# Another order of the expert places, and idle products moved ahead of a loop

### What is the reference?

```
gates = softmax(top 4 of (h @ w_router + b_router))
for each expert e, on the tokens that chose it:
    gate, up = split(x @ w1[e] + b1[e])
    y = ((clip(up) + 1) * gate * sigmoid(1.702 * gate)) @ w2[e] + b2[e]
x = x + g2 * sum over the 4 experts of gate * y
```

### Which lines change?

The order of the ranks in `PLACES` is another one, and idle products are moved: five now stand directly behind the last down product, ahead of the register load and the loop, and two instead of six behind the second bias.

```
-PLACES = [0, 1, 16, 27, 15, 12, 29, 10, 18, 8, 11, 5, 3, ...]
+PLACES = [0, 1, 21, 3, 18, 29, 27, 2, 31, 5, 14, 20, 4, ...]
...
             down(NP - 1)
+            keep_on(5, 3)
...
             second_bias(2)
-            keep_on(6, 0)
+            keep_on(2, 0)
             turn_sum(0)
```

More of the change, by code:

```diff
@@ L35 @@
 GROUPS_OF = [2, 2] + [5] + [4] * 3 + [3] * 11 + [2] * 14 + [1]
-PLACES = [0, 1, 16, 27, 15, 12, 29, 10, 18, 8, 11, 5, 3, 17, 22, 21, 9, 28, 19, 7, 4, 30, 25, 13, 14, 24, 20, 2, 31, 6, 23, 26]
+PLACES = [0, 1, 21, 3, 18, 29, 27, 2, 31, 5, 14, 20, 4, 15, 11, 12, 10, 13, 19, 16, 28, 7, 26, 30, 6, 9, 22, 23, 25, 8, 24, 17]
 TG = 32
```

### What did one profiled run look like?

How to read it: one execution, slowest core, us unless ns; L and a number is a source line. 1 busy time by engine, 2 the same in 40 slices (tenths; PEclk the granted TensorE clock), 3 DMA queues, 4 the chain that set the end, 5 groups by cost and what they waited for, 6 DMA issues and landing times.

```text
span 1973.5 us, 37757 instructions
## 1 busy us (share of the span) xinstructions
PE 1914.9 (97%) x16221; PEld 1065.6 (54%) x16221; DVE 804.5 (41%) x1495; ACT 423.9 (21%) x914; POOL 236.0 (12%) x173
## 2 busy tenths in 40 slices
PE   8999999999999999999999899979999999999998
PEld 4455544344344334333434334335588888888887
DVE  5979875111111111111111011115567678654465
ACT  3323512111011101110101011102234444431102
POOL 0000000000000000000000000011343444360011
PEclk9999999999999999999999999989999999999999
DMA  8375788999999999999999999984121122122221
GB/s 343 120 279 200 282 327 315 420 419 420 420 419 420 420 401 421 419 420 420 420 419 419 421 377 380 421 351 189 65 90 67 69 76 80 67 86 86 86 86 64
DMA packets 103160, 552.85 MB, mean 280 GB/s; under 512 B 14224, under 2 KB 25232, under 8 KB 48208
## 3 DMA queue, kind: packets, MB, share of 16 engines
q1 hardware_dynamic: 81344, 516.84, 64.8%
q10 hardware_dynamic: 14592, 16.77, 2.4%
q0 software_dynamic: 7056, 16.79, 2.3%
HBM read 532.12 MB, written 26.08 MB: 283 GB/s over the span
## 4 chain that ended last, share of the span: by engine, by line
PE 76%; SPq 11%; DMA 9%; DVE 3%; issue 1%; ACT 0%; POOLq 0%; DVEq 0%; ACTq 0%
PE psum L1117 24%; PE psum L931 20%; SPq L470 10%; PE psum L939 10%; PE psum L600 7%; DMA arena<-in_w 5%; PE psum L1076 3%; DMA ring<-in_w 2%; DMA arena<-in_mod_slabs 1%; PE psum L1204 1%; PE psum L1223 1%; PE psum L924 1%; PE psum L909 1%; PE psum L947 1%; DMA h_rows<-ring 1%
## 5 line engine op out<-in xcount | busy, mean ns | idle before, releaser
L931 PE MATMUL psum<-arena,ring 128*32 128x512 f32 x3816 | 424.0, 593 | 7.6 <-DMA arena<-in_w 7.0
L931 PEld LDWEIGHTS psum<-arena,ring 128*32 128x32 f32 x3816 | 123.8, 110 | 286.4 <-issue 284.3
L2119 DVE TENSOR_SCALAR h_t<-psum 128x512 f32<-128x512 f32 (+3 forms) x33 | 27.4, 829 | 557.8 <-PE psum L931 557.8
L939 PE MATMUL psum<-arena,h_t 128*32 128x256 f32 x3696 | 212.1, 380 | 6.8 <-DMA arena<-in_w 6.8
L1463 ACT ACTIVATE ring<-psum,mods,gain 128x64 f32<-128x64 f32 (+3 forms) x264 | 85.4, 428 | 595.0 <-PE psum L909 595.0
L1117 PE MATMUL psum<-ring 128*128 128x256 f32 x768 | 171.1, 379 | 0.0
L939 PEld LDWEIGHTS psum<-arena,h_t 128*32 128x32 f32 x3696 | 114.9, 110 | 102.7 <-issue 17.9
L2437 POOL DMA_INDIRECT ring<-h_rows,row_i x33 | 32.7, 991 | 1136.4 <-PE psum L909 829.3
L1117 PEld LDWEIGHTS psum<-ring 128*128 128x128 f32 x768 | 145.8, 190 | 20.1 <-issue 0.3
L1117 PE MATMUL psum<-h_t,ring 128*128 128x256 f32 x672 | 154.3, 379 | 0.3 <-ACT arena L1537 0.3
L1117 PEld LDWEIGHTS psum<-h_t,ring 128*128 128x128 f32 x672 | 126.4, 190 | 23.8 <-issue 7.7
(11 more groups left out here) (483 smaller groups left out, 2175.1 us busy)
## 6 DMA issues: line engine op xcount, KB each, us to landing
arena<-in_w SPq DMA_DIRECT2D x272, 1024.0 KB, 27.2
ring<-in_w SPq DMA_DIRECT2D x90, 1024.0 KB, 27.1
ring<-in_pairs SPq DMA_DIRECT2D x40, 1024.0 KB, 4.8
work<-in_w SPq DMA_DIRECT2D x22, 1024.0 KB, 27.4
ring<-in_dot_slabs SPq DMA_DIRECT2D x40, 512.0 KB, 5.9
ring<-in_mod_slabs SPq DMA_DIRECT2D x6, 2048.0 KB, 11.6
ring<-in_proj_slabs SPq DMA_DIRECT2D x24, 512.0 KB, 4.1
y_rows<-arena SPq DMA_DIRECT2D x3, 3584.0 KB, 25.1
```

The lines of the kernel that those rows point to most:

```text
L931: mm = pe.matmul(psum[32 * j:32 * j + 32, g, :], x_e[:, c * tokens + g * TG:c * tokens + g * TG + TG], slot[s][:, j * S:(j + 1) * S], star ...
L939: mm = pe.matmul(psum[32 * j:32 * j + 32, 6 + g // 2, (g % 2) * 256:(g % 2) * 256 + 256], h_e[:, g * 256 + half * P + 32 * c:g * 256 + hal ...
L2119: dve.tensor_scalar(gate, psum[:, 0:groups, 0:256], LIMIT, None, ALU.min).then_inc(sem("gate clipped"), 1)
```

### What were the times without the change?

| what | value |
|---|---|
| median of three runs | 1975.48 us |
| profiled execution, its own time | 1974.8 us |
| its span, first to last instruction | 1973.5 us |
| TensorE busy | 1914.9 us, 97% |
| VectorE, ScalarE, GpSimd busy | 804.5, 423.9, 236.0 us |
| weight loads of the stream, 1 MB each | 367 of 384, lines 466 to 470 |
| DMA rate in the expert stage | about 420 GB/s, with a few dips |

### What was predicted before the run?

The 384 weight loads were taken to bound the end of the expert stage. Places +3.7 and idle products -4.2 gave -0.5 on the profiled 1974.8, so 1974.3 us; the forecast's own range was 1971.3 to 1977.8, the whole range 1966.5 to 1980.

### What happened to the run time?

About level: a run takes 0.25% more time than it did.

The changed kernel is slower by a quarter of a per cent: 1977.77 us as the median of 18 executions (1972.82 to 1980.4) against 1972.27 for the kernel before (18 executions, 1969.32 to 1976.71). The ratio is 1.0025 with a 95% interval of 1.0018 to 1.0033, so +4.9 us, between 3.5 and 6.5. Forecast was -0.5; 61 in 100 stood on a change within 0.2%, 15 in 100 on slower. The three executions of before that were known ahead had a median of 1975.48; with more of them it is 3 us lower.

What follows compares the result with a forecast made beforehand.

Steps and rivals of the forecast that it cites:

- The places: Expert stage, new order of PLACES: early place of five costs 4.0 us, late place's 0.3 goes, so +3.7.
- the early place: Place of five groups, now eighth: load queue runs dry before the issue at 552.2; costs 4.0 us, bounds 0 to 7.
- the rest of the order: Places of four groups at fourth, eleventh and fourteenth: cost nothing more, as the queue shrinks by only 6 us of work.
- the late place: Place of five groups as 28th in the kernel before: delayed landings by only 0.3 us despite the DMA rate's dip.
- theory E: From a follow-up experiment, not the prediction: a late place of five costs about 2 us.
- the rival of the mean rate: Load stream at 1170 to 1190: 8.9 us lost by mean DMA rate are won back; -9.1, 1965.7 us; chance 13%.
- The rival of no early cost: Eighth place: the queue still holds enough at 552, so only -0.3 - 4.2 = -4.5, 1970.3 us; chance 13%.
- The idle products: TensorE behind the last expert product: moved products cover the loop's branch and bring the second turn sooner, -4.2 us.
- The slower rival: Loop's first branch starts only behind the five products; nothing gained, early place's 3.7 remains: 1978.5 us; chance 18%.
- the first turn: TensorE's turn of the first tile's sum: at 1333.8 instead of 1340.29, 6.5 us sooner.
- The second turn: TensorE's turn of the second tile: starts at 1343.5 instead of 1348.12, so -4.6 us.
- the second tile's gather: VectorE's second tile needs the gather issued at 1331.10, landing 7.5 us later at 1338.6, however early TensorE is.

### Why was the prediction wrong, step by step?

**The places: right in the mechanism of the pause, near in size, and that in part by luck.** Forecast for the early place were a begin at 513.6, the next issue at 552.2, a landing at 558.1 instead of 553.9, so 4.0; the profile has 514.59, 553.12 and 557.92 instead of 553.9. This gap between two landings is 6.7, 6.7 and 8.5 us in the three profiles with the new order, and 2.5 to 3.0 in the twelve with the old. From the first landing of the stream to the last there are 972.4 to 976.2 us in the twelve profiles with the old order and 977.9, 979.5 and 980.7 in the three with the new, means of 974.6 and 979.4: +4.8 for the forecast's +3.7. The timed runs have +4.7.

But the forecast let the stream run as before on both sides of the pause, and it doesn't. Counted by line 470's loads, the new order is on average 2.0 us sooner from the 1st landing to the 80th, the last one ahead of the pause; 4.6 later in the gap; 4.7 later again from the 81st to the 301st (590.7 to 591.0 us instead of 586.0 to 586.4); 2.1 sooner from there to the 351st (130.7 instead of 132.7 to 132.9); and 0.4 sooner over the rest. Nothing in the forecast made all but the gap cancel: that is luck. Of the 4.7 behind the pause 1.3 are there with the place of five late as well (587.5, one profile), so the rest of the order, which the forecast had at nothing, may cost something; no run divides it further.

The last landing of the changed profile was 6.3 us later than that of before, not 3 to 4. The first loads of the stream land at 339.25 in the one and 342.53 in the other, and the seven profiles of before spread over 338.7 to 342.5 there. The load ahead of the pause lands at 551.2 in both, so the 6.3 are lost behind it: 4.0 at the pause, 4.8 more by the 301st landing, less 2.5 by the end.

**Why the late place costs little.** I had argued that most engines run ahead of the slowest and that their idle time costs nothing. The semaphore events, one for each of the 16 engines and load, show the lead: for the load issued at 1157.67 the first engine was done 19.8 us ahead of the last. For the load ahead of the early pause (issued at 521.79 in the profile of before, at 524.82 in that of the changed kernel) it is 10.1 and 6.3 us. The late pause is shorter than the work that the slowest engine still has: the load of 1164.52 lands at 1191.4, after the next issue at 1188.23. The early one isn't: 551.2 against 553.12. The late pause had little to spare, 3.1 us, and at the load of 1188.23 the lead is 1.5. Its price isn't settled to the microsecond. The 2.1 us by which the kernels without a late place are sooner from the 301st to the 351st landing are near theory E's 2, but they aren't the place's alone: other transfers take 5.7% of that stretch in the profile of before and 4.8% in the changed kernel's, some 1.3 us, which leaves an estimated 0.8 for the place, where the forecast had 0.3. The Trainium skill states in "DMA: Bandwidth & Descriptors" (Why a DMA increments its semaphore by 16 and not by 1) that the engines finish independently and only the full 16 mean landed; these events agree. The Trainium skill's rule in "Perfetto Trace Analysis" (Identifying the Most-Contended Engine), to go by HBM utilization, taken alone, made the rival of the mean rate. It fell: by the mean rate the kernel with the late place would lose 9.8 us and the changed one 6.1, and the first is the faster by 4.9. The rival of no early cost fell too.

**The idle products: this term failed, and with it the forecast.** Forecast -4.2 (between -3.4 and -4.6); measured -0.2 with intervals to -2.8. So the +3.7 of the places had nothing to set it off. In its parts:
- That the products cover the branch held: 0.3 to 0.5 us of standing still in five profiles instead of 3.7 to 4.9. The slower rival, an uncovered branch, put 1978.5 close to the measured time, but its mechanism isn't there. It named the wrong half of the change.
- That the first turn comes 6.5 sooner held against that profile: 19.6 us behind the last landing instead of 26.0.
- The second turn was to follow 29.4 us behind the last landing (1343.5 - 1314.1 in the forecast). It follows after 29.7 to 31.3 in four of the five profiles with the change's idle products, and after 32.1 in the fifth. I had let the second tile's gather land at 24.5, as once seen; where VectorE waits for it, it lands 25.9 (changed kernel), 26.5 and 27.7 us behind the last load (1342.27 and 1343.56 less 1315.8). That takes about 1.4 of the 4.6.
- The larger part: I took one execution of before for all of them. Its fall of the clock was the long one. In two of seven profiles of before, and in one of two of the new order with the old products, the fall was short and the tail 30.3 to 31.1, no longer than with the change. There is nothing to win in such executions.

What stays open: the seven profiles of before have a mean tail of 33.05 us against 30.75 in the five with the change's products, 2.3 us, and the timed runs show -0.2. All seven profiled executions have a mean clock of 0.989 to 0.991, and 30 of the 64 timed ones have 0.992 or more. The profiled executions of before are thus no fair sample of the timed ones; why, and what the tail is at a mean clock of 0.992, no trace here shows.

**The sum.** -0.5 was +3.7 - 4.2; measured +4.9 is +4.7 and -0.2. The absolute forecast of 1974.3 started from a profile of 1974.8, 2.5 over the later median of before, and so came nearer, by luck, to the measured 1977.77 than the change that it forecast did.

### What carries over to other kernels?

The landings of this stream were paced by the slowest of 16 engines, up to 20.5 us behind the first. A dip of the mean rate cost little here (an estimated 0.3 to 0.8 us) where the slowest engine still had work queued at the next issue, and 4.0 to 5.8 where it had run out 1.8 to 3.7 us before it; so compare the landing of the last load ahead of a pause with the first issue behind it. A pass that frees no slot for long belongs where the stream has built up its lead, late here.

A gain that is read from a fall of the clock in one profile is a gain of that execution only. Look at several executions of the kernel before, at the mean clock of the timed ones too, before such a term goes into a sum at full size; and ask of the next wait (here a gather) how it varies, not where it once landed.

### What was unexpected of the hardware?

The same pause of TensorE, 3.7 to 4.9 us in the loop's branch, was followed by a long fall of the granted clock (second bias in 7.17 us, 1.2 GHz throughout) in five of seven executions and by a short one (4.25) in two. The Trainium skill, "TensorE: Matmul & The Clock Gate" (Part 1: The HAM clock gate), has the gate watch the array in a rhythm that runs free of the program; by that the same instructions can meet it differently each time, and the nine profiles with the old products agree: six long, three short.

The lead of the fastest DMA engine over the slowest grew through the stage, in the seven profiles of the kernel before from 6.9 to 8.2 us at line 470's 68th load to 19.7 to 20.5 at the load of 1157.67. At the first load behind the changed kernel's pause it was 0.3: all engines waited for the same issue.
